# An encoder block on eight cores: the mixer's values projected token-major, 256 neighbour tokens appended, rotary halves turned by ScalarE

**Profiler page.** The page is one execution under the profiler, slowest core; times in us unless marked ns, Lnnn a source line. Parts: engine busy times, 40 slices in busy tenths (PEclk is TensorE's granted clock), DMA queues, the critical chain, the costliest instruction groups (busy, mean ns, idle before and its releaser), DMA issues.

```text
span 3973.7 us, 46187 instructions; the slowest of 8 cores (3960.6 to 3973.7 us)
## 1 busy us (share of the span) xinstructions
PE 3667.5 (92%) x17449; PEld 1729.3 (44%) x17794; DVE 1544.0 (39%) x2443; ACT 518.4 (13%) x893; POOL 340.8 (9%) x643
## 2 busy tenths in 40 slices
PE   6699999999799999999999988886799999999996
PEld 2244444444344545445445434443344444444442
DVE  5622323226446222222222644444556323223236
ACT  2000000002221100101001221111142000000011
POOL 0000000110000110111011000000000011000001
PEclk9899999999899999999999999998899999999998
DMA  7335454455545856757568432221304445353447
GB/s 152 64 60 83 72 81 76 78 94 116 121 83 94 146 85 110 128 86 125 103 104 138 83 59 55 55 56 28 80 27 80 72 83 93 67 87 52 86 76 168
DMA packets 140471, 348.25 MB, mean 88 GB/s; under 512 B 30688, under 2 KB 41056, under 8 KB 140000
## 3 DMA queue, kind: packets, MB, share of 16 engines
q0 software_dynamic: 91376, 291.61, 44.4%
q1 hardware_dynamic: 48880, 53.67, 4.4%
HBM read 609.54 MB, written 23.07 MB: 159 GB/s over the span
## 4 chain that ended last, share of the span: by engine, by line
PE 88%; DVE 6%; issue 3%; DMA 2%; ACT 1%; DVEq 0%; SPq 0%; POOL 0%; ACTq 0%; POOLq 0%
PE ps L490 55%; PE ps L526 23%; PE ps L437 4%; PE ps L674 1%; PE ps L605 1%; DMA wfm<-w1gu 1%; DVE XN L927 1%; PE ps L537 1%; PE ps L470 1%; PE ps L479 1%; DVE den L1199 1%; DMA HB<-xT_oth 1%; DVE HB L1305 1%; PE ps L575 1%; DVE RS L921 0%
## 5 line engine op out<-in xcount | busy, mean ns | idle before, releaser
L490 PE MATMUL ps<-XN,wfm 128*128 128x512 bf16 x10127 | 2290.1, 383 | 121.8 <-DMA wfm<-w1gu 48.7
L490 PEld LDWEIGHTS ps<-XN,wfm 128*128 128x128 bf16 x10368 | 1020.7, 99 | 1352.1 <-issue 190.0
L526 PE MATMUL ps<-actb,wd 128*128 128x512 bf16 x4140 | 909.2, 379 | 4.4
L526 PEld LDWEIGHTS ps<-actb,wd 128*128 128x128 bf16 x4224 | 413.3, 98 | 498.4
L992 DVE SCALAR_TENSOR_TENSOR HB<-ps,HB 128x512 f32<-128x512 f32 x384 | 265.6, 692 | 540.2 <-PE ps L526 522.0
L757 ACT ACTIVATE sg<-sg 128x512 f32<-128x512 f32 x264 | 166.0, 629 | 2264.1 <-DVE sg L965 2264.0
L965 DVE TENSOR_TENSOR sg<-ps,RS 128x512 f32<-128x512 f32 x264 | 182.1, 691 | 634.8 <-PE ps L490 634.2
L973 DVE TENSOR_TENSOR sg<-sg,ps 128x512 f32<-128x512 f32 x264 | 181.6, 688 | 625.6 <-PE ps L490 610.4
L977 DVE TENSOR_TENSOR actb<-sg,RS 128x512 bf16<-128x512 f32 x264 | 182.8, 692 | 28.6 <-DVE sg L973 1.4
L1321 POOL DMA_DIRECT2D wfm<-w1gu x176 | 94.2, 539 | 994.1 <-PE ps L490 971.0
L715 ACT ACTIVATE sqg<-HB 128x512 f32<-128x512 f32 x210 | 131.6, 630 | 265.5 <-DVE HB L992 157.0
(11 more groups left out here) (151 smaller groups left out, 1466.5 us busy)
## 6 DMA issues: line engine op xcount, KB each, us to landing
wfm<-w1gu POOLq DMA_DIRECT2D x176, 512.0 KB, 6.8
wd<-w1d POOLq DMA_DIRECT2D x128, 352.0 KB, 4.8
wfm<-w2gu POOLq DMA_DIRECT2D x88, 512.0 KB, 5.2
wfm<-win POOLq DMA_DIRECT2D x68, 512.0 KB, 5.4
wd<-w2d POOLq DMA_DIRECT2D x80, 352.0 KB, 5.9
HB<-xT_oth SPq DMA_DIRECT2D x32, 256.0 KB, 13.6
HB<-xT_own SPq DMA_DIRECT2D x32, 256.0 KB, 6.1
wfm<-wck POOLq DMA_DIRECT2D x16, 512.0 KB, 9.3
```

The costliest lines, as they stand in the source:

```text
L490: ins = nc.tensor.matmul(ps[:], wt[:, k, :], XN[:, k, hs(hf)], start=k == 0, stop=k == KC - 1)
L526: ins = nc.tensor.matmul(ps[:], wd[:, j, :], ACTB[j][:, hs(hf)], start=j == 0, stop=j == G - 1)
```

**Timings so far.**

| | us |
|---|---|
| profiled execution, own time | 3974.77 |
| its span, slowest core | 3973.7 |
| spans of the 8 cores | 3960.6 to 3973.7 |
| PE busy | 3667.5 (92%) |
| DVE busy | 1544.0 (39%) |
| ACT busy | 518.4 (13%) |
| mean granted TensorE clock | 0.970 to 0.972 |

**Computes.**

```python
h = x
h = h + 0.5 * swiglu(rmsnorm(h, ffn1_norm), ffn1_w_gate, ffn1_w_up, ffn1_w_down)
h = h + hybrid_mixer(rmsnorm(h, mix_norm), positions, w_in, pool_w, pool_scale, w_out)
h = h + memory_cross_attention(rmsnorm(h, cross_norm), rmsnorm(mem, mem_norm), w_cq, w_ck, w_cv, w_co)
h = h + 0.5 * swiglu(rmsnorm(h, ffn2_norm), ffn2_w_gate, ffn2_w_up, ffn2_w_down)
return rmsnorm(h, final_norm)

def hybrid_mixer(u, positions, w_in, pool_w, pool_scale, w_out):
    z = u @ w_in                                # 2048 -> pool 512 | q 1536 | k 1536 | v 1536
    q, k = rope(q, positions), rope(k, positions)
    # 12 heads of 128 = 3 groups of 4; (window, dilation) = (128,1), (512,4), (2048,16):
    # a query sees strided keys at most window/2 tokens away, on both sides
    outs, lses = per group: dilated_window_attention(q, k, v, window, dilation)
    wts = softmax(lses over the 3 groups)
    attn = sum(wts * outs)                      # head j of each group merged -> 512
    pool = multiscale_pool(u_pool)              # centred means over 2/4/8/16 tokens, minus the token
    return concat([pool, attn]) @ w_out
```

**Patch.**

- The other half: only group 2's four heads still take keys and values from all of its 1024 tokens. For groups 0 and 1 and for the pool, the normalised input of the 256 tokens that are nearest to the own half is stored (`OXH`, `XH`) and projected with the own tokens, as extra columns (`kh`, `uh`, value tiles 8 and 9). The host orders the other half's tokens so that these 256 come first.
- Values are projected with the tokens as the stationary operand, for a pair of heads at once (256 columns), so they come out token-major. No transposes are left in either stage; ScalarE scales by 1/rms per token while it copies them out.
- Rotary halves are turned by two ScalarE copies from PSUM across the partitions, where one copy and a float32 permutation matmul did it.
- Group 2 is computed in 8 tiles of 128 queries by 2 x 128 keys (masks for the residue), in place of 16 blocks of 64 queries by 128 keys. Numerator and denominator share a bank and are moved by one instruction.
- Attention steps are spread between half projections; the pool comes first, and the output projection begins with 7 of its 8 chunks while the last head is merged.
- The rotary angles of FFN 1 are computed four steps at a time, behind each f, the tables are kept in DRAM meanwhile, and the first down weights no longer wait for them. The memory's normalisation moves from `oth` to the beginning of the own FFN 1; gains and squares for it are now made in `oth`.
- At the end the first 512 tokens are normalised while the second 512 are still projected.

```diff
 def oth_order():
...
+    work = [('k', h, hf) for h in range(4) for hf in range(2)]
+    work += [('v', pr, u) for pr in range(2) for u in range(8)]
+    prep = [('prep', c, hf) for hf in range(2) for c in range(KC)]
+    for n, unit in enumerate(work):
+        yield unit
+        if n == 3:
+            yield ('halo',)
+        if n >= 4:
+            yield from prep[(n - 4) * 32 // 20:(n - 3) * 32 // 20]
...
 def att_steps(j, g):
...
+        if t < 8:
+            steps.append(('score', j, g, t))
+        if g == 0 and j and t < 2:
+            steps += [('merge', j - 1, 2 * t), ('merge', j - 1, 2 * t + 1)]
+        if t >= 2:
+            steps.append(('value', j, g, t - 2))
     return steps
+def value_tiles(g):
+    return 10 if g < 2 else 8
+def weave(bulk, held):
+    n = len(bulk)
+    for i, unit in enumerate(bulk):
+        yield unit
+        yield from held[i * len(held) // n:(i + 1) * len(held) // n]
...
 def mixer_order():
...
+    yield from u(3)
+    yield from u(2)
+    yield from v(0, 0)[:6]
+    yield ('pw', 3)
+    yield from v(0, 0)[6:]
+    yield from u(1)
+    yield from v(1, 0)[:5]
+    yield ('pw', 2)
+    yield from v(1, 0)[5:]
+    yield from u(0)
+    yield from v(2, 0)[:4]
+    yield ('pw', 1)
+    yield from v(2, 0)[4:]
+    yield ('pw', 0)
     held = []
     for j in range(4):
         for g in range(3):
-            rate = max(1, (len(held) + 5) // 6)
-            swaps = []
-            for kind in 'qkv':
-                for hf in range(2):
-                    yield (kind, j, g, hf)
-                    yield from swaps
-                    swaps = []
-                    yield from held[:rate]
-                    held = held[rate:]
-                    if kind != 'v':
-                        swaps.append(('swap', kind, j, g, hf))
-            yield from held
-            yield ('vt', j, g)
+            bulk = []
+            if (j, g) == (1, 2):
+                bulk += v(0, 1)
+            if (j, g) == (2, 0):
+                bulk += v(1, 1)
+            if (j, g) == (2, 1):
+                bulk += v(2, 1)
+            bulk += [(kind, j, g, hf, part) for kind in 'qk' for hf in range(2) for part in range(2)]
+            if g < 2:
+                bulk.append(('kh', j, g))
+            yield from weave(bulk, held)
             held = att_steps(j, g)
-    yield from held
+    yield from weave([('wop', i) for i in range(3)], held)
+    for i in range(4):
+        yield ('merge', 3, i)
+        yield ('wop', 3 + i)
+    yield ('wop', 7)
+    for i in range(8):
+        yield ('wof', i)
+    for i in range(8, 32):
+        yield ('wo', i)
...
+                yield ('mstat', 0, 0)
+            if i >= 6:
+                yield from MEMORY[(i - 6) * 64 // 82:(i - 5) * 64 // 82]
...
+            if t == 0:
+                return [9, 1, 0], 0
+            if t == 7:
+                return [7, 6, 8], 256
+            return [t + 1, t, t - 1], 128
+        if g == 2:
+            return [t, 8 + t], 1920
+        r, lb = t // 2, t % 2
+        base = 640 + 640 * (r // 2)
+        if lb == 0:
+            return [8 + r % 2, t + 1, t], base
...
+        def project_v(key, ring, wts, tokens):
+            ps = next_bank(key, ring)
+            for k in range(KC):
+                flat = wts[k // 8][:].rearrange("p k c -> p (k c)")
+                ins = nc.tensor.matmul(ps[:, 0:256], tokens(k), flat[:, k % 8 * 256:(k % 8 + 1) * 256],
+                                       start=k == 0, stop=k == KC - 1)
             ins.then_inc(pe_done.h, pe_done.up(key))
...
+                    if p == 2 and gi == NG - 1 and n_ == 18:
+                        stat('fin', 0, 'F')
...
+            elif st[0] == 'uh':
+                g = st[1]
+                pe.wait_ge(xh_in, 16)
+                ps = next_bank(st, 'F')
+                for side, at in ((0, slice(248, 256)), (1, slice(0, 8))):
+                    for k in range(KC):
+                        ins = nc.tensor.matmul(ps[:, side * 8:side * 8 + 8], wt[:, k, :], XH[:, k, at],
+                                               start=k == 0, stop=k == KC - 1)
+                ins.then_inc(pe_done.h, pe_done.up(st))
+                used()
+            elif st[0] == 'pw':
...
+            elif st[0] in 'qk':
+                kind, j, g, hf, part = st
+                if (hf, part) == (0, 0):
                     wt = weights()
-                project_x(st, 'A', wt, 'mixw', hf)
-                if hf == 1:
+                if part == 0:
+                    next_bank(st[:4], 'A')
+                ps = PS[bank_of[st[:4]]]
+                for k in range(8 * part, 8 * part + 8):
+                    ins = nc.tensor.matmul(ps[:], wt[:, k, :], XB[:, k, hs(hf)], start=k == 0, stop=k == KC - 1)
+                if part == 1:
+                    ins.then_inc(pe_done.h, pe_done.up(st[:4]))
+                if (hf, part) == (1, 1) and (kind == 'q' or g == 2):
...
+            elif st[0] in ('wop', 'wof', 'wo'):
+                i = st[1]
+                oc, hf = i // 2, i % 2
+                key = ('wo', oc, hf)
+                if st[0] != 'wof':
+                    if hf == 0:
+                        wts[oc] = (weights(), loads[0] - 1)
...
+                if st[0] == 'wop':
+                    pe.wait_ge(act_done, act_done.at(('ccp', 0, 1)))
+                    pe.wait_ge(dve_done, dve_done.at(('cca', 2, 3)))
+                else:
+                    pe.wait_ge(dve_done, dve_done.at(('cca', 3, 3)))
+                for k in {'wop': range(7), 'wof': range(7, 8), 'wo': range(8)}[st[0]]:
+                    ins = nc.tensor.matmul(ps[:], wts[oc][0][:, k, :], CCP[:, k, hs(hf)] if k < 4 else CCA[:, k - 4, hs(hf)],
+                                           start=k == 0, stop=k == 7)
+                if st[0] != 'wop':
...
+        def turn_halves(key, ps, out, w):
+            nc.scalar.copy(out=out[0:64, 0:w], in_=ps[64:128, 0:w]).then_inc(act_done.h, act_done.up(('turned0', key)))
+            nc.scalar.copy(out=out[64:128, 0:w], in_=ps[0:64, 0:w]).then_inc(act_done.h, act_done.up(('turned', key)))
...
+                if p == 2 and n == 18:
+                    root(after, 0)
...
+        def memory_input():
+            for c in range(KC):
+                dve.wait_ge(mem_in[c // 2 % 4], 16 * (c // 8 + 1))
+                col = gain_col['mem'] * KC + c
+                V.tensor_scalar(out=MN[:, c, :], in0=MF[c // 2 % 4][:, c % 2, :], scalar1=GN[:, col:col + 1],
+                                scalar2=None, op0=ALU.mult).then_inc(dve_done.h, dve_done.up(('mn', c)))
+                if c:
+                    dve.wait_ge(act_done, act_done.at(('sqm', c)))
+                    own()
+                    V.tensor_tensor(out=ACM[:], in0=SQM[c % 2][:], in1=ACM[:], op=ALU.add).then_inc(
+                        dve_done.h, dve_done.up(('acm', c)))
...
-                    if p == 0 and hf == 1 and 3 <= f < 7:
-                        angles(f - 3)
...
+                    if p == 0 and hf == 1 and f >= 2:
+                        for step in range(4):
+                            next(turns, None)
...
+                    if last and after == 'fin' and n == 20:
+                        inverse('fin', 0)
+                        own()
+                    if last and after == 'fin' and n > 20:
+                        for c in range((n - 21) * 16 // 11, (n - 20) * 16 // 11):
+                            final(c, 0)
...
-        def rotate(q, ps, cos, sin, t1, t2, out, key):
+        def rotate(key, ps, turned, cos, sin, t1, out, done, w):
+            dve.wait_ge(act_done, act_done.at(('turned', key)))
             own()
-            V.tensor_tensor(out=t1[:], in0=q, in1=cos, op=ALU.mult).then_inc(dve_done.h, dve_done.up('t1'))
-            V.tensor_tensor(out=t2[:], in0=ps, in1=sin, op=ALU.mult).then_inc(dve_done.h, dve_done.up('t2'))
+            V.tensor_tensor(out=t1[:, 0:w], in0=ps[:, 0:w], in1=cos, op=ALU.mult).then_inc(dve_done.h, dve_done.up('t1'))
+            emptied[key] = ('dve', dve_done.n)
+            V.tensor_tensor(out=turned[:, 0:w], in0=turned[:, 0:w], in1=sin, op=ALU.mult).then_inc(
+                dve_done.h, dve_done.up('t2'))
...
-            V.tensor_tensor(out=out, in0=t1[:], in1=t2[:], op=ALU.add).then_inc(dve_done.h, dve_done.up(key))
+            V.tensor_tensor(out=out, in0=t1[:, 0:w], in1=turned[:, 0:w], op=ALU.add).then_inc(
...
+                rs = RS['mixo'][:, 0:256]
+                for c in range(KC):
+                    V.tensor_tensor(out=OXH[:, c, :], in0=XA[:, c, 0:256], in1=rs, op=ALU.mult).then_inc(
+                        dve_done.h, dve_done.up('oxh'))
+            elif st[0] == 'prep':
                 c, hf = st[1:]
+                dve.wait_ge(tab_out, 64)
+                dve.wait_ge(x_in[c][hf], 32)
...
+        def gather():
+            while pending:
+                j, g, t = pending.pop()
+                src = PS[bank_of['nd', j, g, t]][:, 0:256].rearrange("p (w q) -> p w q", w=2)
```

(138 more changed lines are left out.)

1050 lines of the change are left out of this document (483 added, 567 removed).

**After the run.** New time over old: 0.9271, so faster.

The changed kernel takes 0.9271 of the time of the kernel before (95% interval 0.9258 to 0.9284), some 290 us less; its times lie at 3683 to 3687 us where those of before lie at 3973 to 3976. In some executions of every kernel the cores of one die or both are granted a lower clock and take longer: all times here leave these out (which leaves one time, 3849.0 us, for the first experiment), and of the changed kernel and of that experiment the views show the other die of such an execution.

A forecast was written before the change was run, and what follows sets the result against it. The prediction took TensorE to bound the kernel almost everywhere, counting matmuls and starved stretches. Savings of 150 + 35 + 108 + 15 = 308 us from 3974 gave 3665 us, 8 times in 10 between 3600 and 3735.

The forecast's parts named there:

- the case that was to end slower: Own mixer: weight loads and broken-up half projections keep TensorE waiting at half clock, 480 us double, near 4060 us; slower 0.02.
- 150 us net on the projections: Other half's projections, 248 us before, shrink to about 85; less the moved normalisation's cost, net 150 us less.
- forecast at 85 us: Other half's projections: TensorE needs some 60 us, VectorE's rotations, gains and squares 75 to 85, so about 85 us.
- The memory's normalisation ahead of the first gates: Start of the own FFN: the normalisation now precedes the first gates and holds their banks, another 10 to 15 us.
- FFN 1 of the other half: Angles and held-back weights cost 38 us of idle TensorE at clock 0.80; spread out, 35 us come back.
- The mixer: Own mixer up to the last output matmul: from 628 us to 520, so 108 us less.
- 480 us of TensorE's work: Own mixer: q and k, values, neighbour keys, pool, attention and output together take about 480 us.
- 40 us for everything else: Own mixer: 40 us added for first loads, the pool's start, merges and some lowered clock.
- The attention's 92 us: Own mixer: the attention matmuls were put at 92 us of TensorE's work.
- The 15 us for strided tokens as stationary operands: Own mixer's value projections: 15 us extra on 105 because strided tokens load slowly.
- The tail: End of the kernel: the tail of 39.7 us loses half of its normalisation, about 15 us.

The follow-up runs named there:

- the first experiment: Kernel before, with only group 2's four heads of the other half projected, rotated, transposed and stored, groups 0 and 1 left out; 3849.0 us, ratio 0.968.

**Why the prediction was right.**

The forecast was 3665 us (3600 to 3735), 308 us less; the change gave about 290 us less, 3684 us by the ratio. That it is only 19 us off is in part luck. On core 6 the other half's two stages gave 22 us more than forecast (14 and 8), while the mixer gave 19 less, the own FFN 1 lost 6 more, the cross-attention lost 11 that weren't forecast, and the tail gave 3 less. Two of the stretches were also taken too long in the kernel before, 248 us for 242 and 628 for 619, which promised 15 us that were not there. And the case that was to end slower, a mixer at half clock, was put at 4060 us; with the forecast's own terms it comes to some 4145.

**Main cause: less work for TensorE in the other half.** Its projections gave 177 of the some 290 us; the mixer gave 89, the other half's FFN 1 gave 43, and small losses took some of it. The forecast put 150 us net on the projections, because head groups 0 and 1, eight of the twelve heads, no longer project keys and values from all of the other half's 1024 tokens. The stage went from 242 to 66 us, 177 less, and the own FFN 1 behind it grew by 19. With only those heads left out of the kernel before, it took 3849.0 us instead of 3973 to 3976, 124 to 127 us less, and the stage 115 us instead of 242. Projecting the 256 neighbour tokens with the own ones gives about 28 us of this back in the mixer, so a third of the whole gain is this one cut. The other 50 us of the stage are the removed permutation matmuls and transposes, a wait of 23.6 us for VectorE at its start, and the lowered clock; they were read from the trace, and of them only the permutation matmuls were tried by themselves. The stage was forecast at 85 us because of VectorE's work in it; this was mis-sized by 20 us. VectorE's last gains and squares ran until 1040 us while TensorE began the own FFN at 1023 us: the engine that was taken for the limit needn't finish before the next stage starts.

**The memory's normalisation ahead of the first gates** was to cost 10 to 15 us. It is one wait of 16.5 us, and the stage grew by 14 to 19. TensorE and VectorE in the changed kernel there (start, length, engine, line, operation, count, idle before):

```profile
1042.27 3.62 PE L561 MATMUL ps<-XB,wfm 128*128 128x512 bf16 x16
1062.36 12.83 PE L561 MATMUL ps<-XB,wfm 128*128 128x512 bf16 x51 [16.47 <-DVE sg L1108]
...
1041.07 6.57 DVE L1034 RECIPROCAL RS<-RS 128x512 f32<-128x512 f32 x2 [0.94 <-ACT RS L821]
1047.82 0.62 DVE L1072 TENSOR_SCALAR mn<-mf,GN 128x256 bf16<-128x256 f32 x2 [0.18 <-DVE RS L1034]
```

All eight banks are full at 1046 us; VectorE does two reciprocals (6.57 us) and then the 16 chunks of the memory, until 1061 us, and only then empties the first gate.

**FFN 1 of the other half** was to give back 35 us; it gave 40 to 43. The forecast named two causes together, the angles in a lump and the down weights that were held back until the angles' buffers were free. With the lumps put back into the changed kernel, but not the hold, FFN 1's down projections began 10 us later; the other 33 us are what is left for the hold, which was not put back by itself. The weight queue is in order: behind one transfer that waited 52.2 us, the gates' weights waited too, and TensorE 37.8 us for them.

**The mixer** was to drop by 108 us to 520; it dropped by 89, from 619 to 530. The forecast was 480 us of TensorE's work and 40 us for everything else. Measured were 465 us of work and 65 us idle, so two errors partly cancel. With each matmul counted only until the next one starts (core 5), the work in us compares like this:

| term | forecast | measured |
|---|---|---|
| q and k | 166 | 177 |
| values, own and neighbour tokens | 105 + 15 | 100 |
| attention | 92 | 65 |
| neighbour keys | 15 | 14 |
| pool | 30 | 37 |
| output projection | 56 | 59 |
| sums of squares | none | 11 |

The attention's 92 us fits groups counted to their own ends: in the kernel before its rows add up to 85 us that way, and to 63 us counted to the next start. In the same way the permutation matmuls "cost" 51 us by their row and 43 counted to the next start, and the wide ones 0.238 us each instead of 0.247. The 15 us for strided tokens as stationary operands did not appear: values projected from tokens 8 apart ran at 28.9 us for 256 matmuls, 0.113 us each, no slower than the memory's matmuls of 256 columns with contiguous weights (61.1 us for 512, 0.119). The 0.145 us that the forecast took for it was measured on transposes of only 64 tokens that lie 16 apart. The Trainium skill, "TensorE: Matmul & The Clock Gate", section "Weight-path perf modes — Fast Weight Load (FWL) and DoubleRow", says that the fast weight load reads its chunks of columns packed or strided. The trace agrees as far as the pace goes: a single load took longer, 144 ns on average instead of 103, but it stayed hidden. The scores, whose moving operand is strided, did slow down: 64 of them by 0.16 us and 96 by 0.05, an estimate of 15 us from the paces in the last section.

**What a matmul's time is worth** is the step that the forecast's method hid. It counted matmuls, but most of the mixer's gain is waiting: TensorE's work fell by 19 us and its idle time by 69. The forecast's 40 us for the waits had no row behind it. With the halves turned by ScalarE alone the kernel before gained 35 us; its mixer gained only 12 for 43 us of removed matmuls, because 12 us became idle time and 19 went into longer matmuls, at a clock of 0.88 instead of 0.90. With the weave undone in the changed kernel 63 us were lost: 34 of idle time and 27 of longer matmuls, at a clock of 0.84 instead of 0.94. With the permutation's load put back into the changed mixer it took 30 us more for 45 us of busy time. So the mixer's 89 us are not a sum of independent savings, and the weave is the largest part that was tried. Two others were only read from the traces: the transposes took 15 us in the mixer before, and TensorE waited 33.5 us ahead of them; neither is left when the values are projected token-major. That change, like the new tiling of group 2, was not tried by itself.

The pool is the plainest case. In the kernel before it stood alone behind the last head:

```profile
2757.00:2832.00 75.00, 36.65 (x133) 14.88 (x136) 26.75 (x40) 5.05 (x8) 5.53 (x10) 0.77 0.29 48
...
PE ps L654 <- DVE pl L1243: 25.0, 4, 8.1
PE ps L437 <- DMA wfm<-win: 19.1, 1, 19.1
```

75 us for 36.65 us of matmuls at a clock of 0.77 (the first of these waits begins before the window). In the changed kernel the pool's sums run beside the first value projections, and TensorE waits 3.3 us in all from 2068 to 2170 us. That the pool's new place saves the 38 us of idle time in this window was read from the traces; the place was not tried by itself.

**The cross-attention** grew by 11 to 13 us, which the forecast missed. Waits of TensorE there, changed kernel, core 5, 2592 to 2725 us:

```profile
PE ps L774 <- DVE XB L1044: 8.6, 3, 3.6
PE ps L525 <- DVE ACC L1051: 3.0, 1, 3.0
```

The output projection now begins while the last head is merged, so VectorE comes to its adds, gains and squares late (58.84 us busy of the last 77 us) and TensorE has to wait for it at the next stage, 11.6 us. Before, the same place cost 0.8 us. So a part of what the early start gained was probably given back here; the early start was not tried by itself.

**The tail** fell by 12 us, for the 15 forecast.

**What still holds the new mixer up** seems to be VectorE's order. Its instructions in the changed kernel near the end of a head:

```profile
2516.54 0.69 DVE L1216 TENSOR_TENSOR t<-ps,COS 128x512 f32<-128x512 f32 x1 [2.64 <-ACT sw L835]
...
2518.54 1.12 DVE L1301 TENSOR_TENSOR nd<-ps,nd 128x256 f32<-128x256 f32 x2
```

VectorE stands 2.64 us for ScalarE's turned half, then rotates, and only then empties the two banks of the value step; TensorE waited 3.86 us for those. VectorE was busy 53% of 2169 to 2515 us, so its order looks like the cause rather than its load. No other order was tried.

**What to carry to other kernels.**

Adding up the matmuls that a change removes is sound only where the trace shows TensorE busy; where it waits on a chain through other engines, first ask which wait will take the freed time, and give such work something to hide behind. Take the work of a stretch from the busy time of its window, not from the sum of its rows. The largest single gain may be the work that need not be done at all: here two thirds of the heads needed 256 of the 1024 neighbour tokens at most. And look at the head of an in-order queue: one held-back transfer, or one rotation that waits for another engine, costs whatever stands behind it.

**What the runs showed of the hardware that was not expected.**

A strided moving operand slowed the matmuls; a strided stationary one did not, at the same steps. In the changed kernel, three score matmuls of 128 columns (bf16, full clock) with contiguous queries and keys have a length of 0.33 us, three with tokens 4 apart 0.52 us, and two with tokens 8 apart 0.62 us. The start of the next line gives the pace: 0.056, 0.11 and 0.22 us each, twice and four times the contiguous one.

```profile
2203.47 0.33 PE L716 MATMUL ps<-qg,kg 128*128 128x128 bf16 x3
2203.64 0.33 PE L731 MATMUL ps<-pt,vg 128*128 128x128 bf16 x3
...
2216.90 0.52 PE L716 MATMUL ps<-qg,kg 128*128 128x128 bf16 x3
2217.24 0.35 PE L731 MATMUL ps<-pt,vg 128*128 128x128 bf16 x3
...
2243.84 0.62 PE L716 MATMUL ps<-qg,kg 128*128 128x128 bf16 x2
2244.28 1.91 PE L697 MATMUL ps<-XB,wfm 128*128 128x512 bf16 x8
```

Queries (moving) and keys (stationary) are strided alike there, but other rows have the stationary operand strided alone. In the kernel before, eight transposes with tokens 4 apart as the stationary operand take 0.61 us, as many as with contiguous tokens; and the value projections with tokens 8 apart run at 0.11 us each, half of the 0.22 of those scores, with twice the columns. So the moving operand, the queries, sets the scores' pace. Only the transposes of 64 tokens that lie 16 apart are slow; there the step and the number of columns differ at once. First those two groups of transposes, then the weight loads (mean ns) for tokens 8 apart and for contiguous weights in the changed kernel:

```profile
1068.43 0.61 PE L537 MATMUL ps<-IDB,vts 128*128 128x128 bf16 x8
...
1098.37 1.18 PE L537 MATMUL ps<-IDB,vts 128*64 128x128 bf16 x8
...
L569 PEld LDWEIGHTS ps<-wfm,XA 128*128 128x128 bf16 x256 | 28.0, 144 | 3.2 <-issue 2.8
L561 PEld LDWEIGHTS ps<-XA,wfm 128*128 128x128 bf16 x126 | 12.9, 103 | 15.9 <-issue 2.4
```

Reciprocals on VectorE were dear: 1.75 us for 256 float32 columns and 6.55 us for 1024, where a multiply of as many took 0.42 and 1.23 us. The Trainium skill, "VectorE: DVE Perf Modes", section "First, the fixed hardware budget", describes the reciprocal as an iterated divide with a repeat count of 8; the ratio here is 4 to 5.
